# One decoder layer on eight cores: one program for all of them against two programs, four cores with two samples each and four with none

## The chip, the cores and the metric

The kernel runs on all eight cores of one Trainium2 chip. Every core executes the same compiled program on inputs of its own and there is no exchange between cores. The time is the device time of the slowest core, in microseconds (us). Cores 0 to 3 lie on one die, 4 to 7 on the other.

## What is computed

One layer of a hybrid decoder is applied to a prompt of 1024 tokens and to 8 sample sequences of 4 new tokens each (with 1024 cached tokens per sequence), D = 1024, 16 heads of 64, F = 2816. Cut to what matters:

```python
x = LN1(ALPHA * x + 0.5 * SwiGLU_1(x))
h = x @ w_in                                  # -> q | k | v | conv_in (2D) | gates (2D)
z = q @ k.T / sqrt(64) + b_sb[head]           # strictly causal: key position < query position
A = exp(log_sigmoid(z) + sum over later keys j of log_sigmoid(-z[j])) @ v
B = silu(LN(depthwise_conv31(a * sigmoid(g)))) @ w_proj_b
mix = (sigmoid(g_a) * (A @ w_proj_a) + sigmoid(g_b) * B) @ w_out
x = LN2(ALPHA * x + mix)
x = LN3(ALPHA * x + 0.5 * SwiGLU_2(x))
```

A sample's query sees its 1024 cached keys (8 pages of 128 rows, found through `page_table`) and its own new ones. Outputs are y, the new k and v and the last 30 rows of the gated conv input, for prompt and samples.

## The kernel before

All data are float32. A float32 product is made in one of two ways. The wide ones split each operand into a high part (rounded to the format fp32r) and the rest: `wh`, `wl` for a weight tile, `xa` and `xb` (index 0 high, 1 low) for activations, and each product is three matmuls, high x high, high x low and low x high. The narrow ones (`whole_linear`, L550, and L1958, L2032) multiply plain float32, and each such matmul appears in the trace as two records.

Each core owns one block of 128 prompt tokens and one sample sequence (4 new tokens), so that `NQ` = 132 token columns get the whole layer. Keys and values of the other seven blocks are computed again on every core, LN1 and first FFN included: two "near" blocks before the own one go with it (`TA` = 2 x 128 + 132 = 388 columns, tensors ending in a), and five "far" blocks are 640 columns in two chunks of `CH` = 320 (`BOTH`, tensors ending in b). Which blocks are near and far turns with the core: `order = [(c + 1 + k) % NB for k in range(NB)]`. Blocks that lie after the own one are computed too and then masked (`vis`, `mask`: a term of -2^60 on the score). All cores therefore do the same work.

The stages, in TensorE's order:

- `ffa_pe`, `downa_pe` (L630, L524 with `xa`, L651): first FFN for the 388 columns; tiles of 128x1024 weights stream through `load_tile` in the order of `stream()`; ScalarE makes the high parts (L457), VectorE or GpSimd the low ones (L462).
- `ffb_pe`: first FFN for the 640 far columns, cut into 44 slots s. In each slot stands one up tile (`upb_pe`, L524 with `xb`: per 128 rows of the contraction 3 parts x 2 chunks), and after every fourth the down product (`downb_pe`, L846). Side work is placed in the slots: 4 to 19 the own block's projections (`ka` L524 with `xa`; q, a, g and gates by `own_linear` L537 and L539; v by L992, which makes per pair of channels three blocks of 128 tokens and then one of the 4 new ones), with the depthwise convolution on VectorE (`tap`, `TAPS_EVEN`); 20 to 23 the conv norm (L570, L1172) and the scores of the sample against its cached pages (`sample_pe` L1228, new keys L1217); 24 to 27 the sample's stick-breaking chain on `zs` and `es`; 28 to 31 its values (L1256, L1268); from 32 on the near blocks' attention (`near_pe`) and the output of the sample (L1248).
- GpSimd fetches the pages with an indirect DMA each (`load_page`, L1331) into three buffers `pg` (`ASLOTS` = 3): 8 of `cache_k`, 8 of `cache_v`; a load waits until the page three before it has been used (`s_scores`, `sv_used`).
- `gap_pe`: the last down product (L1506), LN1 of the far columns (means L1512, variances L1519), three of the `pb` tiles and the first two key tiles (L1526), whose low parts VectorE writes at L1652.
- `far_pe`: the other keys (`step_pe` L1702) and the values (L1711) of the far blocks, and the far attention.
- `mix_pe`, `ff2_pe`: projections, LN2, second FFN and LN3 over the `NQ` columns (L550, L1958, L2032, L1973).

The engines run statically ordered streams that wait for each other on semaphores. SyncE only issues loads of weight tiles.

Of the kernel before, what the change touches and what calls it, by code (L numbers as in the profile page):

```python
# [8 lines left out]
ACT = mybir.ActivationFunctionType  # L9
# [6 lines left out]
P = 128  # L16
# [5 lines left out]
NQ = P + DQ  # L22
# [13 lines left out]
PAGES = 8  # L36
POOL = 80
# [190 lines left out]
def side_jobs():  # L228

    jobs = []  # L230
    for s in range(CONV_SLOT, CONV_SLOT + 2 * KB):
        jobs += [tile for tile in side_tiles(s) if tile[0] != "va"]
        if s % 4 == 3:
            jobs += [("va", s // 4 - 1, b) for b in range(NEAR + 2)]
    return jobs
# [6 lines left out]
def job_kept(job):  # L242

    if job[0] == "ka":
        return "ka_kept", job[1] + 1
    if job[0] == "va":
        return "va_kept", (NEAR + 2) * job[1] + job[2] + 1
    return "own_kept", own_number(*job) + 1


JOBS = side_jobs()
JOB_BANK = {job: 4 + n % 4 for n, job in enumerate(JOBS)}
JOB_AFTER = {job: job_kept(JOBS[n - 4]) if n >= 4 else None for n, job in enumerate(JOBS)}
# [3 lines left out]
KEYS = SEQ + DQ  # L257
# [14 lines left out]
    "own_kept", "conv_sig", "glu_done", "tap_done", "tail_saved", "q_set", "gate_done",  # L272
# [3 lines left out]
    "s_scan", "s_log", "s_a", "s_turned", "s_at", "sv_used", "om_done", "om_sum", "so_out", "so_kept",  # L276
# [12 lines left out]
def build(nc, A, O):  # L289
    with ExitStack() as top:  # L290
# [22 lines left out]
        v_new = sb("v_new", [DQ, D])  # L313
        wdw, hist = sb("wdw", [P, KB, CW]), sb("hist", [P, KB, HIST])
        avg = sb("avg", [P, P])
        ident = sb("ident", [P, P])
        smask, b_rows = sb("smask", [SROWS, DQ]), sb("b_rows", [2 * SROWS, 1])
        lnp, bgate, bdw = sb("lnp", [P, 8, KB]), sb("bgate", [P, 2 * KB]), sb("bdw", [P, KB])
        halo, iota = sb("halo", [P, 1]), sb("iota", [P, 1])
        pages_i, rows_i = sb("pages_i", [P, PAGES], I32), sb("rows_i", [P, PAGES], I32)  # L320
        b_rep, vis, carry = sb("b_rep", [P, H]), sb("vis", [P, NB]), sb("carry", [P, H])
        eps, one = sb("eps", [P, 1]), sb("one", [P, 1])
        row_sum, row_mean = sb("row_sum", [P, 2]), sb("row_mean", [P, 2])
# [21 lines left out]
        with ExitStack() as c:  # L345
            vb_all = sb("vb_all", [P, FAR, D], F32, c)
            lsq = sb("lsq", [P, KB, NQ], F32, c)
            assert FAR * D + KB * NQ <= GB
# [7 lines left out]
        with ExitStack() as c:  # L356
            zs, es = sb("zs", [SROWS, KEYS], F32, c), sb("es", [SROWS, KEYS], F32, c)
            sat = sb("sat", [P, PAGES + 1, SROWS], F32, c)
            pg = sb("pg", [P, ASLOTS, D], F32, c)
# [31 lines left out]
        with ExitStack() as c:  # L391
            clog = sb("clog", [P, 2, NQ], F32, c)
            with ExitStack() as early:
                own, glu = sb("own", [P, 3, NC], F32, early), sb("glu", [P, NC - DQ + CW - 1 + DQ], F32, early)
                taps = sb("taps", [P, 2, NC], F32, early)
            with ExitStack() as middle:
                csq = sb("csq", [P, KB // 2, NQ], F32, middle)
                sb("csq_rest", [P, 184], F32, middle)
                qsb = sb("qsb", [P, KB, SROWS + 2 * DQ], F32, middle)
            with ExitStack() as late:  # L400
# [4 lines left out]
        q_rows = qsb[:, :, :].rearrange("p e r -> p (e r)")  # L405

        CONSTS = [(avg, "c_avg"), (ident, "c_ident"), (smask, "c_smask"), (b_rows, "b_rows"),
                  (lnp, "norms"), (bgate, "gate_bias"), (bdw, "conv_bias"), (wdw, "taps"), (hist, "hist"),
# [4 lines left out]
        def place(p):  # L413
            if p < RAW:
                return raw[:, p, :]
            return w_ring[:, p - RAW, :]

        def whole(n, lo, hi):
            return place(PLACE_OF[n])[:, lo:hi]

        def high(n, lo=0, hi=D):
            return wh[:, RING_SLOT[n], lo:hi]

        def low(n, lo=0, hi=D):
            return wl[:, RING_SLOT[n], lo:hi]

        def place_free(sp, n):

            if split(n):
                if RAW_BEFORE[n] is not None:  # L430
                    sem, count = low_done(RAW_BEFORE[n])
                    sp.wait_ge(S[sem], count)
            elif n < W_TAIL:
                sp.wait_ge(S["w_used"], RING_BEFORE[n] + 1)
            elif n >= W_TAIL + len(TAIL_PLACES):
                sp.wait_ge(S["w_used"], n - len(TAIL_PLACES) + 1)
            elif PLACE_OF[n] < RAW:
                sem, count = low_done(SPLIT[-RAW + n - W_TAIL])
                sp.wait_ge(S[sem], count)
            else:  # L440
                sp.wait_ge(S["w_used"], RING_LAST[(PLACE_OF[n] - RAW) % RING] + 1)

        def load_tile(sp, n):
            place_free(sp, n)
            sp.dma_start(place(PLACE_OF[n]), A["w_tiles"][shelf_place(STREAM[n])]) \
                .then_inc(S[f"w_landed{PLACE_OF[n]}"], 16)

        def landed(eng, n):
            eng.wait_ge(S[f"w_landed{PLACE_OF[n]}"], 16 * PLACE_OF[:n + 1].count(PLACE_OF[n]))

        def high_act(act, n):

            if n < W_TAIL and split(n):
                landed(act, n)
                if RING_BEFORE[n] is not None:
                    act.wait_ge(S["w_used"], RING_BEFORE[n] + 1)
                act.copy(high(n), place(PLACE_OF[n])).then_inc(S["w_high"], 1)  # L457

        def low_part(eng, n):

            eng.wait_ge(S["w_high"], FIRST + SPLIT.index(n) + 1)
            eng.tensor_tensor(low(n), place(PLACE_OF[n]), high(n).bitcast(F32), ALU.subtract) \  # L462
                .then_inc(S[f"w_low_{LOW_BY[n]}"], 1)

        def half(h):
            return slice(h * D // 2, (h + 1) * D // 2)

        def load_half(sp, n, h):
            sp.dma_start(raw[:, n, half(h)], A["w_tiles"][shelf_place(STREAM[n])][:, half(h)]) \
                .then_inc(S[f"w_rest{n}" if h else f"w_landed{n}"], 16)  # L470

        def high_half(act, n, h):
            act.wait_ge(S[f"w_rest{n}" if h else f"w_landed{n}"], 16)
            act.copy(wh[:, n, half(h)], raw[:, n, half(h)]).then_inc(S["w_high"], 1)

        def low_half(dve, n, h):
            dve.wait_ge(S["w_high"], FIRST * h + n + 1)
            dve.tensor_tensor(wl[:, n, half(h)], raw[:, n, half(h)], wh[:, n, half(h)].bitcast(F32), ALU.subtract) \
                .then_inc(S["w_low_dve"], 1)

        dve_lows = [FIRST]

        def lows_dve(dve, end):

            for n in range(dve_lows[0], min(end, W_END)):
                if LOW_BY[n] == "dve":
                    low_part(dve, n)
            dve_lows[0] = max(dve_lows[0], end)

        def tile_ready(pe, n):  # L490
            if not split(n):
                return landed(pe, n)
            sem, count = low_done(n)
            pe.wait_ge(S[sem], count)

        highs = [FIRST]

        def highs_to(act, end):

            for n in range(highs[0], min(end, W_END)):  # L500
                high_act(act, n)
            highs[0] = max(highs[0], end)

        lows = [0]

        def lows_to(pool, end):

            for n in range(lows[0], min(end, W_END)):
                if LOW_BY[n] == "pool":
                    low_part(pool, n)  # L510
            lows[0] = max(lows[0], end)
# [3 lines left out]
        def wide_linear(pe, n, x, outs, chunks, ready=None):  # L515

            tile_ready(pe, n)
            for kb in range(KB):
                if ready:
                    sem, first = ready  # L520
                    pe.wait_ge(S[sem], first + kb + 1)
                for k, (w, part) in enumerate(((high, 0), (high, 1), (low, 0))):
                    for out, cols in zip(outs, chunks):
                        mm = pe.matmul(out, w(n, kb * P, (kb + 1) * P), x[:, part, kb, cols],  # L524
                                       start=(kb == 0 and k == 0), stop=(kb == KB - 1 and k == 2))
            return mm

        def own_linear(pe, n, bank, operand, width, ready=None):

            tile_ready(pe, n)  # L530
            out = ps[:, bank, 0:2 * width]
            for kb in range(KB):
                if ready:
                    sem, counts = ready
                    pe.wait_ge(S[sem], counts[kb])
                both = operand(kb)
                pe.matmul(out.rearrange("p (h n) -> p h n", h=2), high(n, kb * P, (kb + 1) * P), both,  # L537
                          start=(kb == 0), stop=False, skip_group_check=True)
                mm = pe.matmul(out[:, 0:width], low(n, kb * P, (kb + 1) * P), both[:, 0, :],  # L539
# [1746 lines left out]
```

## Time and profile before

| | us |
|---|---|
| median of 3 runs | 1306.04 (1305.44 to 1306.29) |
| the profiled execution, its own time | 1305.11 |
| its span, slowest core (7) | 1303.3 |
| spans of the eight cores | 1300.3 to 1303.3 |
| TensorE busy | 1286.7 (99%) |
| VectorE, ScalarE, GpSimd busy | 681.4, 487.4, 336.0 |
| DMA | 171.75 MB, mean 132 GB/s |

The profile is one execution on the slowest core. "Busy" counts only instructions that an engine executes; "x" is a count of records. The chain of waits is followed back from the last instruction.

### The profile page before, as it was taken

The numbers are of one execution on the slowest core, as the hardware profiler recorded it, in microseconds if no ns is written. First come the engines' busy times: TensorE is split into PE (matmuls) and PEld (weight loads), VectorE is DVE, ScalarE is ACT, GpSimd is POOL, SyncE is SP. The second block draws the span as 40 slices with busy tenths as digits, with TensorE's granted clock in tenths as the row PEclk, the third lists the DMA queues.
The fourth block names the chain that finished last, engine by engine and source line by source line (L and its number), as shares of the span: only waits on it lengthen the run. The fifth ranks groups of instructions, "written<-read, shape, count | busy, mean of one in ns | idle before, by whom it ended". The sixth has DMA issues, their size and how long they took to land.

```text
span 1303.3 us, 21876 instructions; the slowest of 8 cores (1300.3 to 1303.3 us)
## 1 busy us (share of the span) xinstructions
PE 1286.7 (99%) x9089; PEld 1249.3 (96%) x9089; DVE 681.4 (52%) x1153; ACT 487.4 (37%) x712; POOL 336.0 (26%) x183
## 2 busy tenths in 40 slices
PE   9999999999999999999999999999999999999997
PEld 8999999999999999999999997998998999999997
DVE  4224222223676785767851340468667877375443
ACT  5333443323454352543522422255445555301001
POOL 2655655457102001020044525213150000001000
PEclk9999999999999999999999999999999999999999
DMA  6643344342344352544474324112122212397892
GB/s 192 201 157 120 122 130 130 113 129 66 104 143 137 123 149 80 166 131 127 149 178 138 122 67 149 66 66 65 49 98 63 84 33 66 128 307 251 292 294 87
DMA packets 52345, 171.75 MB, mean 132 GB/s; under 512 B 7956, under 2 KB 10644, under 8 KB 52248
## 3 DMA queue, kind: packets, MB, share of 16 engines
q1 hardware_dynamic: 46448, 158.29, 38.8%
q0 software_dynamic: 2304, 8.39, 1.9%
q10 hardware_dynamic: 3496, 3.69, 1.4%
q8 instruction: 72, 1.18, 0.4%
q14 instruction: 25, 0.20, 0.1%
HBM read 167.92 MB, written 2.42 MB: 131 GB/s over the span
## 4 chain that ended last, share of the span: by engine, by line
PE 94%; DVE 3%; issue 1%; ACT 1%; DMA 0%; DVEq 0%; ACTq 0%
PE ps L524 39%; PE ps L846 11%; PE ps L550 8%; PE ps L651 7%; PE ps L537 4%; PE ps L1711 4%; PE ps L992 3%; PE ps L1702 3%; PE ps L2032 3%; PE ps L539 2%; PE ps L1506 1%; PE ps L1958 1%; PE ps L630 1%; PE ps L1773 1%; PE ps L1757 1%
## 5 line engine op out<-in xcount | busy, mean ns | idle before, releaser
L462 POOL TENSOR_TENSOR wl<-raw,wh 128x1024 fp32r<-128x1024 f32 x117 | 282.4, 2426 | 587.4 <-ACT wh L457 587.2
L457 ACT CAST wh<-raw 128x1024 fp32r<-128x1024 f32 x202 | 208.9, 1048 | 341.0 <-PE ps L524 123.4
L524 PE MATMUL ps<-xb,wh 128*128 128x320 f32 x1408 | 265.9, 311 | 0.0
L524 PEld LDWEIGHTS ps<-xb,wh 128*128 128x128 f32 x1408 | 220.3, 188 | 4.6 <-issue 4.0
L524 PE MATMUL ps<-xa,wh 128*128 128x388 f32 x800 | 207.0, 340 | 0.0
L524 PE MATMUL ps<-xb,wl 128*128 128x320 f32 x704 | 160.5, 309 | 0.0
L524 PEld LDWEIGHTS ps<-xa,wh 128*128 128x128 f32 x800 | 145.3, 188 | 0.0
L524 PE MATMUL ps<-xa,wl 128*128 128x388 f32 x400 | 135.3, 338 | 0.0
L462 DVE TENSOR_TENSOR wl<-raw,wh 128x1024 fp32r<-128x1024 f32 x85 | 103.2, 1223 | 38.6 <-ACT wh L457 38.4
L524 PEld LDWEIGHTS ps<-xb,wl 128*128 128x128 f32 x704 | 117.7, 188 | 0.0
L923 DVE TENSOR_TENSOR acc_b<-acc_b,ps 128x640 f32<-128x640 f32 x80 | 65.6, 821 | 98.1 <-PE ps L846 98.1
L846 PE MATMUL ps<-ghb,wh 128*128 128x320 f32 x320 | 99.4, 311 | 0.5 <-DVE acc_b L923 0.5
L846 PE MATMUL ps<-ghb,wl 128*128 128x320 f32 x320 | 98.9, 309 | 0.0
L846 PE MATMUL ps<-glb,wh 128*128 128x320 f32 x320 | 98.8, 309 | 0.0
L718 DVE SCALAR_TENSOR_TENSOR tma<-tma,ps 128x388 f32<-128x388 f32 x22 | 12.3, 559 | 145.7 <-PE ps L524 138.8
L1077 DVE SCALAR_TENSOR_TENSOR taps<-glu,wdw,taps 128x162 f32<-128x162 f32 x224 | 83.5, 448 | 0.0
L537 PE MATMUL ps<-xa,wh 128*128 128x264 f32 (+1 forms) x320 | 79.3, 338 | 0.0
L524 PEld LDWEIGHTS ps<-xa,wl 128*128 128x128 f32 x400 | 75.1, 188 | 0.0
L539 PE MATMUL ps<-xa,wl 128*128 128x132 f32 (+1 forms) x320 | 73.5, 230 | 0.0
L904 DVE SCALAR_TENSOR_TENSOR tmb<-tmb,ps 128x640 f32<-128x640 f32 x22 | 18.1, 821 | 92.5 <-PE ps L524 92.4
L699 DVE TENSOR_TENSOR acc_a<-acc_a,ps 128x388 f32<-128x388 f32 x88 | 48.2, 557 | 31.4 <-PE ps L651 31.4
L846 PEld LDWEIGHTS ps<-ghb,wh 128*128 128x128 f32 x320 | 60.1, 188 | 2.0 <-issue 1.0
(262 smaller groups left out, 2343.3 us busy)
## 6 DMA issues: line engine op xcount, KB each, us to landing
raw<-in_w_tiles SPq DMA_DIRECT2D x226, 512.0 KB, 4.0
w_ring<-in_w_tiles SPq DMA_DIRECT2D x66, 512.0 KB, 5.4
acc_b<-in_xb_t SPq DMA_DIRECT2D x8, 320.0 KB, 4.7
raw<-in_w_tiles SPq DMA_DIRECT2D x4, 256.0 KB, 7.5
acc_a<-in_xa_t ACTq DMA_DIRECT2D x4, 194.0 KB, 7.8
acc_a<-in_xa_t SPq DMA_DIRECT2D x4, 194.0 KB, 10.3
x_scratch<-cy ACTq DMA_DIRECT2D x1, 528.0 KB, 2.7
out_k_t<-ka ACTq DMA_DIRECT2D x1, 528.0 KB
```

The source lines that it names most:

```text
L457: act.copy(high(n), place(PLACE_OF[n])).then_inc(S["w_high"], 1)
L462: eng.tensor_tensor(low(n), place(PLACE_OF[n]), high(n).bitcast(F32), ALU.subtract) \
L524: mm = pe.matmul(out, w(n, kb * P, (kb + 1) * P), x[:, part, kb, cols], start=(kb == 0 and k == 0), stop=(kb == KB - 1 and k == 2))
L537: pe.matmul(out.rearrange("p (h n) -> p h n", h=2), high(n, kb * P, (kb + 1) * P), both, start=(kb == 0), stop=False, skip_group_check=True)
L539: mm = pe.matmul(out[:, 0:width], low(n, kb * P, (kb + 1) * P), both[:, 0, :], start=False, stop=(kb == KB - 1), skip_group_check=True)
L550: mm = pe.matmul(ps[:, bank, 0:NQ], whole(n, kb * P, (kb + 1) * P), x[:, kb, :], start=(kb == 0), stop=(kb == KB - 1), skip_group_check=True)
L651: mm = pe.matmul(ps[:, 4 + d % 4, 0:TA], w(n + k, d * P, (d + 1) * P), x[:, 2 * (g % 2) + k, :], start=(k == 0 and i == 0), stop=(k == 1 a ...
L699: dve.tensor_tensor(acc_a[:, d, :], acc_a[:, d, :], ps[:, 4 + d % 4, 0:TA], ALU.add) \
L846: mm = pe.matmul(ps[:, 2 * (d % 2) + c, 0:CH], w(n + k, d * P, (d + 1) * P), x[:, (2 * g + k) % 3, BOTH[c]], start=(k == 0 and i == 0), st ...
L923: dve.tensor_tensor(duo(acc_b[:, d, :]), duo(acc_b[:, d, :]), pset(d % 2), ALU.add) \
L1077: dve.scalar_tensor_tensor(out=dst, in0=src, scalar=wdw[:, i, j:j + 1], in1=dst, op0=ALU.mult, op1=ALU.add).then_inc(S["tap_done"], 1)
L1711: mm = pe.matmul(ps[:, bank, 0:2 * P], xb[:, x, kb, part * P:(part + 1) * P], w(tile, off, off + 2 * P), start=(kb == 0 and k == 0), stop= ...
```

## The change

Two programs are built from the same functions, which now stand inside `program(new, UNSEEN, ...)`: `serving = role(NEW, (True, False))` with new = 8 columns, and `prompt = role(0, (False, False))` with new = 0. Every engine reads the core's number from memory, takes it modulo 2 and branches to one of the two: even cores serve, odd ones do not. `block_of` gives the even cores blocks 0 to 3 and the odd ones blocks 4 to 7.

- A prompt core has 128 own columns (`NQ` = 128, `TA` = 384) and leaves out every part of the sample: `sample_pe` and its likes on all engines, the fourth block of v, the page loads.
- A serving core has `NQ` = 136 and `TA` = 392, and does the sample work for two sequences at once: 32 pages instead of 16 through the same three buffers, two page buffers used side by side on the two halves of the array.
- `UNSEEN` marks a chunk of far columns whose blocks all lie after the own block and are masked. For blocks 0 to 3 the first 320 far columns are such. There a serving core makes only high x high, and leaves out the two matmuls with a low part (`needed`), in L524 with `xb`, L846, L1506, L1526, L1702 and, for the first two of five blocks, L1711.
- The depthwise convolution runs over 128 columns on a prompt core (162 before) and 196 on a serving one. The serving core's history rows come by a DMA of ScalarE for each channel group (`hist_in`).
- The gap is reordered for all: the mean and the centring of the second chunk come earlier (`MEAN_BANK`), the three `pb` tiles stand after them, and the variances of the second chunk stand ahead of the key products instead of among them, with their squares in a buffer of their own (`sqb`).

The diff, cut, without regard to indentation (nearly every line moved right):

```diff
-NQ = P + DQ
+SAMPLES = 2
+NEW = SAMPLES * DQ
+NQ = P + NEW
...
+        def program(new, UNSEEN, cy, sig_a, sig_b, qt, conv_y, x1o, mixr, x2, lsq, gated_h, hidden_h,
+                    tlog, clog, csq, x1_d, acc_a, ka, sqa, gha, gla, tma, xa):
+
+            NQ = P + new
+            TA = OWN + NQ
+            NC = HIST + NQ
...
+            def needed(k, masked):
+
+                return k == 0 or not masked
...
-                    for out, cols in zip(outs, chunks):
+                        for out, cols, unseen in zip(outs, chunks, masked):
+                            if needed(k, unseen):
...
+                        if new:
                     sample_pe(pe, s)
                     near_pe(pe, s - PAIR_SLOT)
...
-                for b in range(NEAR + 2):
+                    for b in range(VALUE_BLOCKS):
...
-            if PAGE_SLOT <= s < PAGE_SLOT + PAGES // 2:
-                for r in (2 * (s - PAGE_SLOT) + ASLOTS, 2 * (s - PAGE_SLOT) + ASLOTS + 1):
+                if PAGE_SLOT <= s < PAGE_SLOT + 4:
+                    for r in range(ASLOTS + 4 * (s - PAGE_SLOT), ASLOTS + 4 * (s - PAGE_SLOT + 1)):
                     pool.wait_ge(S["s_scores"], r - ASLOTS + 1)
                     load_page(pool, r)
...
-            pb_pe(pe, PB_EARLY)
-            var(0, range(4))
-            pe.wait_ge(S["b_cent"], KB)
+                var(0, range(3))
             mean(1)
-            var(0, range(4, KB))
+                var(0, range(3, KB))
+                pb_pe(pe, PB_EARLY)
             pb_pe(pe, PB_EARLY + 1)
             pb_pe(pe, PB_EARLY + 2)
             pe.wait_ge(S["acc_b"], DONE + 2 * KB)
+                pe.wait_ge(S["b_cent"], 2 * KB)
+                var(1, range(KB))
...
-                if 2 <= kb < 6:
-                    var(1, (2 * kb - 4, 2 * kb - 3))
...
+        serving = role(NEW, (True, False))
+        prompt = role(0, (False, False))
...
+            with pe.If(pe.partition_id() % 2 < 1):
+                serving[2](pe)
+            with pe.Else():
+                prompt[2](pe)
...
+def block_of(core):
+    return core // 2 if serves(core) else CORES // 2 + core // 2
```

How TensorE's stream changes at slots 20 and 21, where conv norm and page scores stand (`pg` holds a page, `qsb` the spread queries, `csq` squares of the conv output, `cy` that output). Before:

```order
L524 MATMUL ps<-xb,wh 128x320 x4
L524 MATMUL ps<-xb,wl 128x320 x2
L570 MATMUL ps<-cy,avg 128x132 x8
L1228 MATMUL ps<-pg,qsb 64x128 x16
...
L1172 MATMUL ps<-csq,avg 128x132 x4
L1217 MATMUL ps<-ka,qsb 64x4 x8
L1228 MATMUL ps<-pg,qsb 64x128 x16
```

In the half of the change that a prompt core runs:

```order
L560 MATMUL ps<-xb,wh 128x320 x4
L560 MATMUL ps<-xb,wl 128x320 x2
L606 MATMUL ps<-cy,avg 128x128 x8
...
L1237 MATMUL ps<-csq,avg 128x128 x4
L560 MATMUL ps<-xb,wh 128x320 x4
```

The sample's matmuls are gone and the up tiles follow the norm directly. In the half of a serving core (`sat` holds the second sample's queries here):

```order
L560 MATMUL ps<-xb,wh 128x320 x3
L560 MATMUL ps<-xb,wl 128x320
L606 MATMUL ps<-cy,avg 128x136 x8
L1296 MATMUL ps<-pg,qsb 64x128
L1296 MATMUL ps<-pg,sat 64x128
...
L1237 MATMUL ps<-csq,avg 128x136 x4
L1284 MATMUL ps<-ka,qsb 64x8
L1284 MATMUL ps<-ka,sat 64x8
```

An up tile has four matmuls for each 128 rows instead of six, and each page position is taken by two samples in turn.

TensorE in the gap, from the last down product to the first key product. Before:

```order
L1506 MATMUL ps<-ghb,wl 128x320
L550 MATMUL ps<-conv_y,w_ring 128x132 x8
L1519 MATMUL ps<-tmb,avg 128x320 x4
L1512 MATMUL ps<-tmb,avg 128x320
L1519 MATMUL ps<-tmb,avg 128x320 x4
L550 MATMUL ps<-conv_y,w_ring 128x132 x16
L1526 MATMUL ps<-xb,wh 128x320 x2
```

In the change (the prompt half):

```order
L1588 MATMUL ps<-ghb,wl 128x320
L1603 MATMUL ps<-tmb,avg 128x320 x3
L1595 MATMUL ps<-tmb,avg 128x320
L1603 MATMUL ps<-tmb,avg 128x320 x5
L586 MATMUL ps<-conv_y,w_ring 128x128 x24
L1603 MATMUL ps<-sqb,avg 128x320 x8
L1611 MATMUL ps<-xb,wh 128x320 x2
```

The eight variances of the second chunk moved ahead of the keys, and the `pb` tiles stand together between the two groups.

## Rows read from the trace of the kernel before

**Rows 1.** The page: head and busy time of each engine.

```profile
span 1303.3 us, 21876 instructions; the slowest of 8 cores (1300.3 to 1303.3 us)
PE 1286.7 (99%) x9089; PEld 1249.3 (96%) x9089; DVE 681.4 (52%) x1153; ACT 487.4 (37%) x712; POOL 336.0 (26%) x183
```

**Rows 2.** The chain in order of time: start, length in us, what; wide products.

```profile
54.07 17.00 PE ps L524 x96
314.39 14.08 PE ps L524 x96
350.24 11.29 PE ps L524 x72
365.69 7.08 PE ps L524 x48
378.33 11.34 PE ps L524 x72
406.48 11.30 PE ps L992 x96
```

**Rows 3.** The same chain, slots 20 to 32.

```profile
676.72 7.04 PE ps L524 x48
685.78 1.90 PE ps L1228 x32
687.68 7.24 PE ps L524 x48
695.81 0.97 PE ps L1217 x15
732.08 28.16 PE ps L524 x192
760.94 14.28 PE ps L846 x96
782.26 1.86 PE ps L1256 x4
784.12 1.87 PE ps L1268 x8
834.62 1.77 PE ps L1248 x15
```

**Rows 4.** The same chain, plain float32 products.

```profile
987.60 1.08 PE ps L1519 x4
1184.37 3.60 PE ps L550 x32
```

**Rows 5.** Timeline of the gap: start, length, engine, what, idle before.

```profile
984.70 0.53 PE L1526 MATMUL ps<-xb,wh 128*128 128x320 f32 x2 [0.56 <-DVE xb L1652]
997.71 0.56 PE L1526 MATMUL ps<-xb,wh 128*128 128x320 f32 x2 [1.42 <-DVE xb L1652]
```

**Rows 6.** Transfers: the smallest constant, and the page loads of L1331.

```profile
halo<-in_halo SPq DMA_DIRECT2D x1, 0.5 KB, 2.1
...
L1331 POOL DMA_INDIRECT pg<-in_cache_k,rows_i x8: 937/949/1826, 663.5 to 708.9; - x8
DMA to landing us min/median/max: 3.9/5.1/14.7
```

**Rows 7.** Windows: length, PE, PEld, DVE, ACT, POOL busy (x), clock, DMA.

```profile
417.78:499.40 81.62, 81.62 (x594) 80.90 (x594) 57.58 (x113) 33.34 (x42) 7.24 (x3) 1.00 0.43 130
867.07:959.27 92.20, 90.06 (x651) 83.64 (x650) 65.83 (x97) 45.53 (x67) 22.25 (x10) 1.00 0.21 75
1010.50:1139.50 129.00, 127.86 (x1059) 120.74 (x1057) 85.45 (x99) 66.90 (x107) 3.25 (x7) 1.00 0.24 77
1174.68:1290.80 116.12, 116.11 (x1028) 116.12 (x1029) 53.65 (x94) 10.71 (x31) 3.51 (x7) 1.00 0.78 250
```

**Rows 8.** Windows of TensorE alone, near the start: length, busy (x), clock, DMA.

```profile
10.28:13.90 3.62, 3.62 (x13) 0.53 0.88 273
```

More of the change, by code:

```diff
@@ L233, in side_jobs @@
         if s % 4 == 3:
-            jobs += [("va", s // 4 - 1, b) for b in range(NEAR + 2)]
+            jobs += [("va", s // 4 - 1, b) for b in range(value_blocks(new))]
     return jobs
@@ L443, in load_tile @@
[L443 to L457, printed above, removed]
@@ L472, in high_half @@
[L472 to L488, printed above, removed]
@@ L490, in tile_ready @@
[L490 to L511, printed above, removed]
@@ L528, in own_linear @@
[L528 to L539, printed above, removed]
-                               start=False, stop=(kb == KB - 1), skip_group_check=True)
-            mm.then_inc(S["w_used"], 1)
@@ new lines, in gap_pe @@
+                tile_ready(pe, n)
+                tile_ready(pe, n + 1)
+                pe.wait_ge(S["prod_lo"], 2 * FT)
+                pe.wait_ge(S["silu_done"], 2 * FT)
+                pe.wait_ge(S["prod_done"], 2 * FT)
+                for c in range(2):
+                    for d in range(KB):
+                        down(c, d)
+                        if c and d == 4:
+                            pe.wait_ge(S["az_done"], H)
+                            pe.wait_ge(S["pb_done"], PB_EARLY)
+                            mean(0)
@@ new lines, in keep_warm, with centre_rows @@
+            def keep_warm(pe, times, bank):
+                for _ in range(times):
+                    pe.matmul(ps[:, bank, 0:KB * 30], avg[:, :], wdw[:, :, :].rearrange("p e c -> p (e c)")[:, 0:KB * 30], start=True, stop=True)
+            def centre_rows(dve, what, t):
+                n, k = PLACE[what, t], t if what == "out" else KB + t
+                landed(dve, n)
+                total, mean = row_sum[:, k % 2:k % 2 + 1], row_mean[:, k % 2:k % 2 + 1]
+                dve.tensor_reduce(total, whole(n, 0, D), mybir.AxisListType.X, ALU.add).then_inc(S["row_sum"], 1)
+                dve.wait_ge(S["row_sum"], k + 1)
+                dve.tensor_scalar(mean, total, 1.0 / D, None, ALU.mult).then_inc(S["row_mean"], 1)
+                dve.wait_ge(S["row_mean"], k + 1)
+                dve.tensor_scalar(whole(n, 0, D), whole(n, 0, D), mean, None, ALU.subtract).then_inc(S["row_cent"], 1)
@@ L2158, in _ @@
+            with act.Else():
+                prompt[3](act)
         @block.vector
         def _(dve):
[L2160 to L2165 removed]
+            with dve.If(dve.partition_id() % 2 < 1):
+                serving[4](dve)
+            with dve.Else():
+                prompt[4](dve)
 def shape_constants():
     i = np.arange(P)
[L2170 to L2171 removed]
+    new = np.arange(NEW)
```

3087 lines of the change are left out of this document (1607 added, 1480 removed).

## Prediction

> **What bounds the kernel.** I read the busy times first: TensorE works 1286.7 of 1303.3 us, VectorE 52%, the others less, on eight cores that differ by 3 us [rows 1]. A kernel like this gets shorter only where TensorE gets less work. So I then read the chain of waits, which runs through TensorE almost without a break, and took from it what each kind of matmul costs as a piece's length over its count, because the durations of single records overlap. Wide matmuls: 17.00/96 = 177 ns at 388 columns, 14.08/96 = 146.7 at 320, 11.30/96 = 117.7 at 256 [rows 2], so 0.45 ns per column. A plain float32 record at 132 columns: 3.60/32 = 112.5 ns [rows 4].
>
> After the change the time is the larger of two, that of a prompt core and that of a serving core. I work out both against the profiled execution of 1305.1 us, which is 0.9 us under the median of the runs; over the change of some 40 us that is nothing.
>
> **A prompt core: sample work removed.** All of it lies on TensorE's path, with no idle time around it. The fourth value block is a quarter of four pieces of 11.30: 11.3 us [rows 2]. Page scores: four pieces of 1.90, 7.6; new keys 0.97; the nine transposes are what lies between the end of the four up tiles (732.08 + 28.16 = 760.24) and the next down product at 760.94, 0.7; values 1.86 + 4 x 1.87 = 9.3; output 1.77 [rows 3]. Together 31.6. A wide piece that follows a plain one starts 0.2 us late (7.24 against 7.04, 14.28 against 14.08 [rows 3]); seven such changes go, 1.4. Sum 33.0 us. What they cover: nothing waits that I can find. VectorE, the next busiest in the conv slots, has 57.6 us of work in 81.6 [rows 7], and its taps shrink from 162 to 128 columns while TensorE's share shrinks by 4.4.
>
> **A prompt core: narrower products.** (a) 1776 matmuls (1056 up, 528 down, 192 `ka`) go from 388 to 384 columns, 4 x 0.45 ns each: 3.2 us. (b) The own projections are 320 pairs. In the pair 324 + 162 columns, 16 pairs take 365.69 - 361.53 = 4.16 us, 260 ns; at 264 + 132, 24 pairs take 378.33 - 372.77 = 5.56, 232 ns [rows 2]. The first matmul by its columns is 148 or 121 ns, so the second takes 111 or 112 whatever its width: it is at a floor, that of loading 128 columns of weights. Only the first gains, 8 columns each: 1.2 us. (c) Some 1504 plain records (960 of L550, 352 of L2032, 128 of L1958, 64 in the norms) go from 132 to 128. By columns, (1.08/4 us - 112.5 ns)/188 = 0.84 ns per column [rows 4], 3.4 ns each, 5.1 us. But 112.5 is suspiciously near the floor of (b): if that holds here the gain is 0 to 1.5 ns each, 0 to 2.3 us. I take 3.6, halfway, and keep 0 and 5.1.
>
> The Trainium skill, "TensorE: Matmul & The Clock Gate", section "LDWEIGHTS (loading the stationary operand)", puts a weight load at its columns divided by 1.2 in ns, 107 ns for 128 columns. An estimate by that page leaves the load below the 109 that 128 plain columns need, so (c) would be 5.1 and the time 1.5 lower; the 111 of (b) speaks for a slightly higher floor.
>
> **The gap, on all cores.** TensorE waits 0.56 and 1.42 us there for `xb` [rows 5]. After the change the mean of the second chunk comes when its sums are ready, its squares are done while the `pb` tiles run, and the eight variances (8 x 0.54 us) run without a wait before the keys. Stepping through the order with these durations, the keys start about 4.3 us later than at 984.7 but are not interrupted by the variances, the second chunk's `xb` is then ahead of TensorE (the wait of 1.42 goes), and the first far step starts some 2.4 us earlier. Bounds: 3.5 earlier, or 1 later if ScalarE, which now has two casts ahead of the first rstd, is late.
>
> **The head.** Every engine now reads its core's number by two dependent loads from memory and jumps. No row shows this. Below, it costs 0.1 us; above, two transfers of the smallest kind in series and the fetch of the code at the new place, 3 x 2.1 = 6.3 [rows 6]. I take 4, near the two loads; nothing covers it, since the first weights are issued behind it.
>
> The Trainium skill, "Runtime: NRT & Kernel Launch", sections "The ~15µs preamble/postamble breakdown" and "Instruction fetch mechanics", gives about 1.3 us for such a register load from memory and says that a taken branch out of the fetched window stalls for a fetch. By an estimate from that page the head costs 2.6 us and one fetch, about what I take; it speaks against the change only at this size.
>
> Sum for a prompt core: 1305.1 - 33.0 - 3.2 - 1.2 - 3.6 - 2.4 + 4.0 = **1265.7**.
>
> **A serving core.** Removed: a third of the far products, 704 of L524, 320 of L846, and 32 + 32 + 96 of L1506, L1526 and L1702, 1184 x 146.7 ns = 173.7; and of 480 at L1711 two thirds of two fifths, 128 x 117.7 = 15.1. Together 188.8. Added: four more columns, as above with the sign turned, 9.4, and the second sample, 16.0 (scores 7.6, new keys 1.0, values 7.4 [rows 3]). With head and gap: 1305.1 - 188.8 + 25.4 + 4.0 - 2.4 = 1143 of work and old waits. New waits: (1) Pages. 16 K and 16 V loads pass through three buffers, four per slot; one load in each of eight slots is issued only when the page pair before it is scored, so TensorE waits for 0.95 + 5.1 us [rows 6], about 6.1, eight times: 49. (2) After such a wait the clock may fall: after the start TensorE ran 3.6 us at 0.53 of full rate [rows 8], its level of 1.2 GHz, and lost 1.7; eight times, 14. (3) VectorE. A conv group falls from 81.6 to 67.5 on TensorE against 57.6 + 2 on VectorE; the near slots of 92.2 (five up tiles, two down products) to 71 against 65.8; the far stage of 129.0 to 100 against 85.5 [rows 7]. These come close, so I add 5 per group and 20 for the rest, 40. Sum about **1246**, 20 below the prompt core.
>
> DMA: the densest stage moves 250 GB/s at a share of 0.78 [rows 7]; a prompt core asks for at most 3% more there, and the serving cores are through it earlier.
>
> **Rivals.**
> - *Serving cores set the time.* The mechanism is (1) to (3); they must add 123 us instead of 103. For it: all three kinds lie on one chain, and page loads took up to 14.7 us [rows 6]. Against: the work is 120 us less than a prompt core's. Time 1268 to 1288.
> - *The prompt cores find a new wait* where the sample's matmuls stood between a norm's steps, or the head costs over 6. Each handover of the norm is still covered by an up tile of 7 us, which speaks against. Time 1273 to 1283.
> - *Slower than before.* The three page buffers serialise fully: each of 26 loads behind the first three of K and of V is waited for, 26 x (0.95 + 5.1 + 0.3) = 165 us, and the bursts and up tiles between them run at half rate, about 30 more. A serving core then takes 1143 + 165 + 30 = 1338. It decides from 163 us of waits on; against it, an up tile of 4.7 us stands in each slot and two loads of four are issued ahead.
> - *The split does not do what it says*: if odd cores still carried the sample in some part (v block, waits for it), the time stays near 1297. The order shows no such matmul in their half, so I give it next to nothing.
> - *All narrow terms at their best* (c = 5.1, head 1, gap 3.5): 1260.
>
> **How the numbers follow.** Forecast as summed, 1260 to 1272: 0.66. Serving cores set it: 0.14. New waits or a dear head on prompt cores: 0.10. Below 1260: 0.05. Slower by the pages: 0.03, no change 0.02. A measurement of this kernel tells 0.2% from no change, 2.6 us. The likeliest is 1266. The range 1257 to 1284 takes in the bounds of head, gap and (c) (all against: 1265.7 + 3.6 + 3.4 + 2.3 = 1275) and most of the serving rival. Faster 0.95, same 0.02, slower 0.03.
>
> **What would show it.** The slowest core should be odd, with no record of pages, TensorE busy 98% or more and all odd cores within 3 us; even cores should end 10 to 40 us earlier, with eight waits of about 6 us for `pg` and a clock below 1.00 there. Pieces: 48 up matmuls of `xb` still 7.04 on an odd core and 32 of them 4.7 on an even one; 96 at 384 columns 16.8; 32 plain records 3.5 (3.60 would mean the floor). The first load should be issued about 4 us into the span. I am wrong if an even core is the slowest, if odd cores show TensorE waits over 20 us in all, or if the plain products do not move and the head is over 6.

## The result and the profile after

The changed kernel takes 1303.6 us (median of 20 runs) against 1306.45 before: a ratio of 0.9973 [0.9963, 0.9982]. That is a gain of 0.3% where 3% was forecast. In some executions one die shows a lower clock and is several per cent slower; the ratios and the means below leave these out. The profiled execution took 1303.65, and its cores tell at once what happened. The prompt cores (odd) are near the forecast, the serving cores (even) are the slowest:

```profile
core 6: 1301.5 us, clock 0.946
core 7: 1271.6 us, clock 0.996
```

The page of the slowest core, a serving one, has the busy times and the chain by engine. TensorE is busy 91% of the span, and it has 64% of the chain, where it had 94% before (the last line here is from the kernel before).

```profile
PE 1178.7 (91%) x7953; PEld 1123.9 (86%) x7953; DVE 695.0 (53%) x1155; ACT 484.9 (37%) x713; POOL 351.4 (27%) x199
...
PE 64%; DVE 16%; DMA 9%; issue 4%; ACT 4%; POOL 2%; POOLq 0%; DVEq 0%; ACTq 0%
```

```profile
PE 94%; DVE 3%; issue 1%; ACT 1%; DMA 0%; DVEq 0%; ACTq 0%
```

**Where a serving core's 188.8 us went.** Core 6 in the kernel before was busy 1284.3 us on TensorE in a span of 1301.1. Less 188.8 and with 25.4 more it should be busy 1120.9 (an estimate, by the matmul costs of the rows). It is busy 1178.7, which is 57.8 more for the same matmuls: they ran at a lower clock, 0.946 in the mean. And it idles 122.8 us where it idled 16.8: 106 more. 1301.1 - 163.4 + 57.8 + 106.0 = 1301.5. The waits of TensorE in core 6 (line, what for: us in total, times, longest) make up 112.6 of the idle time; the same list of the kernel before sums to 10.3.

```profile
PE ps L1296 <- DMA pg<-in_cache_k,rows_i: 20.1, 4, 5.5
PE ps L1339 <- DMA pg<-in_cache_v,rows_i: 19.2, 4, 5.2
PE ps L560 <- DVE wl L490: 11.8, 4, 4.3
PE ps L1795 <- ACT vb_all L1816: 11.7, 4, 4.0
PE ps L1035 <- DVE wl L490: 10.6, 6, 3.6
PE ps L1468 <- ACT ea L1496: 7.3, 5, 2.5
```

Core 6 is at the upper end of what serving cores do. From one execution to the next their spans lie between 1289 and 1305 us (mean 1296), those of prompt cores between 1267 and 1272. In the profiled execution the waits are not what differs: on the four serving cores they sum to 112.4 to 114.3, while TensorE is busy 1169.0 to 1178.7. So against the same 1120.9 the clock's part is 48 to 58, and a difference between single serving cores of two runs can be off by some 5 us.

The eight page waits stand where they were forecast. The chain of core 6 through one slot (start, length, what) shows one, and the clock's part in it:

```profile
704.15 5.18 PE ps L560 x32
709.34 1.95 PE ps L1296 x32
711.28 0.22 issue
711.50 5.12 DMA pg<-in_cache_k,rows_i
716.62 0.14 issue
716.75 3.68 PE ps L1296 x32
720.43 10.27 PE ps L884 x64
```

The same 32 matmuls take 1.95 us before the wait and 3.68 behind it (3.6 to 3.7 behind seven of the eight waits, 2.97 behind the first), and the windows (length, PE, PEld, DVE, ACT, POOL busy, clock, DMA) give the clock of each piece: 1.00, 0.84 over the wait, then 0.50 of the full rate, which is 1.2 GHz.

```profile
709.34:711.28 1.94, 1.89 (x32) 1.65 (x32) 0.82 (x1) 1.83 (x3) 0.00 (x0) 1.00 0.85 256
711.28:716.75 5.47, 0.00 (x0) 0.03 (x1) 0.00 (x0) 4.36 (x9) 1.89 (x2) 0.84 0.75 243
716.75:720.43 3.68, 3.68 (x33) 3.35 (x33) 0.00 (x0) 0.00 (x0) 0.00 (x0) 0.50 0.10 40
```

The Trainium skill, "TensorE: Matmul & The Clock Gate", section "HAM oscillation — how this bites in real kernels", describes a kernel in which a wait for a DMA before each group of matmuls is enough to drop TensorE to half rate; the 0.50 agrees.

**The conv slots.** The same two views for a stretch from one down product of the slots to the next: 77.3 us in core 6 (forecast 72.5, of which 67.5 work), 78.45 without a gap in core 7, where it was 81.62 before [rows 7]. Core 6 and then core 7:

```profile
407.34:484.68 77.34, 72.68 (x498) 71.45 (x498) 59.56 (x113) 33.10 (x42) 7.50 (x3) 0.93 0.45 139
```

```profile
419.35:497.80 78.45, 78.45 (x571) 78.45 (x570) 54.86 (x107) 32.87 (x41) 7.19 (x3) 1.00 0.43 135
```

Within that stretch the chain of core 6 leaves TensorE and passes in turn through the taps, a weight tile's low part, its transfer, its high part, and a history load:

```profile
418.75 3.35 DVE taps L1127 x10
...
423.13 3.41 DVE wl L490 x3
...
426.57 4.58 DMA raw<-in_w_tiles
...
431.17 1.06 ACT wh L485
...
432.74 3.72 DMA glu<-in_hist
...
437.30 2.73 DVE taps L1127 x9
```

**A prompt core.** Core 7's chain: 96 wide matmuls at 384 columns take 16.83 (17.00 at 388 [rows 2]), 32 plain ones 3.57 (3.60 [rows 4]); and its first weight tile is asked for at 5.78, so that the first wide product starts at 17.76 where it started at 9.14 before. Before, that load was issued at 0.75 and took 6.50. So of the 8.6 us some 5.0 lie ahead of the load and 3.6 in its longer transfer.

```profile
2.22 3.56 issue
5.78 10.09 DMA raw<-in_w_tiles
...
17.76 10.81 PE ps L666 x48
...
62.18 16.83 PE ps L560 x96
...
1153.00 3.57 PE ps L586 x32
```

### The profile page after: what moved, and what is told of

Same layout as the page of the kernel before. It is cut to its first block, busy times and chain, and to the rows that moved or that the text cites. A ratio compares the mean times of both kernels' runs of the same rounds, so it can differ in the third digit from the quotient of the medians.

```text
span 1301.5 us, 19659 instructions; the slowest of 8 cores (1267.6 to 1301.5 us)
## 1 busy us (share of the span) xinstructions
PE 1178.7 (91%) x7953; PEld 1123.9 (86%) x7953; DVE 695.0 (53%) x1155; ACT 484.9 (37%) x713; POOL 351.4 (27%) x199
## 4 chain that ended last, share of the span: by engine, by line
PE 64%; DVE 16%; DMA 9%; issue 4%; ACT 4%; POOL 2%; POOLq 0%; DVEq 0%; ACTq 0%
PE ps L560 21%; PE ps L586 8%; PE ps L884 7%; PE ps L687 7%; DVE taps L1127 5%; PE ps L1035 4%; DMA raw<-in_w_tiles 3%; DVE wl L490 3%; PE ps L2117 3%; DMA glu<-in_hist 2%; PE ps L1795 2%; PE ps L1339 2%; PE ps L1296 2%; DMA pg<-in_cache_k,rows_i 1%; DMA pg<-in_cache_v,rows_i 1%
## 5 line engine op out<-in xcount | busy, mean ns | idle before, releaser
L560 PE MATMUL ps<-xa,wh 128*128 128x392 f32 x800 | 208.1, 341 | 0.0
L560 PE MATMUL ps<-xa,wl 128*128 128x392 f32 x400 | 135.8, 340 | 0.0
L560 PE MATMUL ps<-xb,wl 128*128 128x320 f32 x352 | 112.6, 320 | 0.0
L1127 DVE SCALAR_TENSOR_TENSOR taps<-glu,wdw,taps 128x196 f32<-128x196 f32 x224 | 92.8, 488 | 0.0
L573 PE MATMUL ps<-xa,wh 128*128 128x272 f32 (+1 forms) x320 | 80.5, 340 | 0.0
L575 PE MATMUL ps<-xa,wl 128*128 128x136 f32 (+1 forms) x320 | 74.3, 232 | 0.0
L560 PEld LDWEIGHTS ps<-xb,wl 128*128 128x128 f32 x352 | 70.2, 199 | 0.0
L735 DVE TENSOR_TENSOR acc_a<-acc_a,ps 128x392 f32<-128x392 f32 x88 | 48.4, 561 | 31.6 <-PE ps L687 31.6
L586 PE MATMUL ps<-x,w_ring 128*128 128x136 f32 x512 | 62.6, 280 | 0.2 <-ACT x L644 0.2
L586 PEld LDWEIGHTS ps<-x,w_ring 128*128 128x128 f32 x512 | 61.0, 190 | 0.5 <-issue 0.5
```

The source lines that it names most:

```text
L586: mm = pe.matmul(ps[:, bank, 0:NQ], whole(n, kb * P, (kb + 1) * P), x[:, kb, :], start=(kb == 0), stop=(kb == KB - 1), skip_group_check=True)
L735: dve.tensor_tensor(acc_a[:, d, :], acc_a[:, d, :], ps[:, 4 + d % 4, 0:TA], ALU.add) \
L1127: dve.scalar_tensor_tensor(out=dst, in0=src, scalar=wdw[:, i, j:j + 1], in1=dst, op0=ALU.mult, op1=ALU.add).then_inc(S["tap_done"], 1)
```

## The experiments

All ratios are to the kernel before, run beside each on the same chip. The last four (e10, e11, e10 again, e12) ran on chips where the kernel before takes 1328 and prompt cores show a clock of 0.98 instead of 0.997; of those only ratios and differences among them count.

**e1, the head by itself.** The program of before, unchanged, stands in both branches of a choice by core number.

```diff
+            with pe.If(pe.partition_id() % 2 < 1):
+                pe_all(pe)
+            with pe.Else():
+                pe_all(pe)
```

> The kernel before, with its one program written twice, once in each branch of the test on the core's number. No work differs between cores. Theory (the jump to the second program costs, the one to the first hardly): in the changed kernel the first load was issued at 2.31 us on an even core and at 5.78 on an odd one, against 0.75 before, and the first wide matmul started at 9.09, 17.76 and 9.14. So even cores should span about 1303 to 1305 us, odd ones about 1312, and the time 1313, ratio 1.006. Rival (the late start of the odd cores comes from something else in their program, or from all cores loading at once): even and odd within 2 us of each other, at 1304 to 1308.

1315.0 us, ratio 1.007 [1.005, 1.009]. Even cores 1303.7 to 1304.4, odd ones 1308.6 to 1310.5, against 1300.3 to 1303.3: about 2 us for the core that falls through to the first program and 7 to 8 for the one that jumps to the second. The head is dear, and only behind the jump.

**e2, the gap by itself.** The kernel before with the reordered gap only.

```diff
-            pb_pe(pe, PB_EARLY)
-            var(0, range(4))
+            var(0, range(3))
             mean(1)
-            var(0, range(4, KB))
+            var(0, range(3, KB))
+            pb_pe(pe, PB_EARLY)
...
```

> The kernel before with one piece of the change alone: the reordered gap between the blocks' two halves (variances after the pb tiles, second chunk's mean in a bank of its own). My prediction gave it 2.4 us of gain, between 3.5 and -1. If that holds, about 1303.5 us against 1305.9 of before, ratio 0.998, the keys start about 4 later and the first far step 2.4 earlier. The rival: the new order costs as much in late casts as it saves in waits, ratio 1.000 +-0.0005, the first far step at the same time.

1303.6 against 1305.9, ratio 0.9982 [0.9972, 0.9992]. From the down product (960.55) to the end of the first keys (1004.46) it takes 43.9 us, 46.2 before (959.27 to 1005.48): 2.3 us. This part is as forecast.

**e3, histories ahead.** The load of a channel group's history rows waits for the taps of the group before, since it lands in their buffer. Here it goes into two small buffers a group ahead, and VectorE copies it.

```diff
-                    act.wait_ge(S["tail_saved"], 16 * i)
-                    act.wait_ge(S["tap_done"], TAPS_DONE * i)
-                    act.dma_start(new_rows[:, :, 0:HIST], A["hist"][:, i, :, :])
+                    for n in range(i + 1 if i else 0, min(i + 2, KB)):
+                        act.dma_start(past[:, n % 2, :, :], A["hist"][:, n, :, :])
...
```

> The changed kernel, with the history rows of a serving core loaded one channel group ahead into a small double buffer and copied from there by VectorE, instead of loaded between ScalarE's sigmoid and the taps. Same result. Theory A (VectorE waits for that transfer, and through it the low parts, the next weight loads and TensorE wait): the eight waits of about 4.4 us each are on the chain, so even cores get some 25 to 35 us shorter, from 1301 to 1266 to 1276, and a conv group of four slots falls from 77.3 to 69 us. The time is then 1273 to 1278. Rival B (VectorE has slack there, the conv slots are slow by the weight loads or the clock): even cores lose less than 8 us, 1293 or more.

1291.8, ratio 0.9905 [0.9873, 0.9937]; even cores 1283.7 to 1289.5, about 10 earlier (9 over all executions). Between the two theories: a stretch between the down products falls from 77.3 to 73.2 to 76.2, not to the 67.5 of TensorE's work. The history load was one link of that chain and not the whole. It stood on the chain with some 4 us for each of eight channel groups, but without it TensorE's waits are only 4 us shorter in core 6 (112.6 to 108.6), so something else there ends nearly as late. The rest of the 10 is busy time, 6 in the mean of the four serving cores, which is within the scatter of the clock's part.

**e4, pages once.** All but the first three of the 32 page loads are left out, so every page product reads those three pages; the sample attention computes something else, with the same instructions.

```diff
-                            pe.wait_ge(S[f"page_in{page_slot(r)}"], 16 * (r // ASLOTS + 1))
+                            pe.wait_ge(S[f"page_in{page_slot(r)}"], 16)
...
-                        load_page(pool, r)
```

> The changed kernel, in which a serving core loads only the first three pages and scores and sums all 32 from these three buffers, with every other instruction in place. It leaves out 29 of the 32 page loads, so the samples' outputs are not the reference's. Theory C (the page waits cost their own length and in addition a low clock after each): TensorE's waits for pages, 20.1 + 19.2 us, go, and the granted clock of these slots rises from 0.84 and 0.81 to above 0.95, which gives back another 10 to 15; even cores fall from 1301 to 1247 to 1252, and the odd ones set the time, 1272 to 1274. Rival D (only the waits count, clock is low for other reasons): even cores at 1262. Rival E (the waits cover for something that is late anyway): even cores above 1275.

1273.3, ratio 0.9749 [0.973, 0.9769]; the time is now that of the odd cores (1267.5 to 1270.8). Core 6 ends at 1235.5, 66.0 earlier, of which 39.3 are the waits; its TensorE busy time falls from 1178.7 to 1150.8, 27.9 for the same matmuls. Over all executions even cores end 57 earlier, and in the mean of the profiled four the busy time falls by 21.5 for 39.4 of waits. So each microsecond of page wait cost another 0.5 to 0.7 in clock.

**e5, both.** e3 and e4 in one kernel (the same page loads left out).

> Both of the edits above together: history one group ahead, and three page loads instead of 32 (29 left out). If A and C both hold and are independent, even cores lose 30 + 52 us and end near 1220, and what is still above the 1143 us of forecast work (about 77) is clock, near and far slots. If the two overlap, even cores end above 1235. The time is that of the odd cores, 1272 to 1274, in both cases; it should not change against the run with the pages alone.

1272.8, ratio 0.9744 [0.9725, 0.9764]; even cores 1224.3 to 1231.7. Core 6 ends 73.5 earlier than in the change: 66.0 and 13.5 for each alone. In the mean of all even cores and executions it is 69 against 57 and 9. So the two add up. About 85 us over my 1143 remain, with no page and no history wait.

**e6, idle filled.** Twelve matmuls that nobody reads run while TensorE waits for a slot's second page pair.

```diff
+                        if page & 1:
+                            fill(pe, 12)
...
```

> The changed kernel, with 12 matmuls of 240 columns into an unused part of a bank before each slot's second page pair, where TensorE of a serving core idles (eight idle stretches of 4.9 on average, 39.3 us in all in core 6). Their results are used by nobody. Theory C (an idle TensorE loses clock, and the page bursts and up tiles after it run at half rate: 3.68 for 32 page matmuls against 1.95 before the wait): the dummies fill most of a wait, the bursts after it take 1.9 to 2.2 again, the granted clock of the even cores rises from 0.95 to 0.96 or more, and the even cores end 8 to 18 us earlier, 1279 to 1291, the time about 1285. Rival D (the clock falls for another cause than the idle stretch, or the dummies are longer than what is left of the wait): even cores 1297 to 1310, bursts still 3.7.

1286.2, ratio 0.9852 [0.9837, 0.9868]; even cores 1279.0 to 1283.4. The page is still as late, but the burst behind it runs at full rate:

```profile
700.47 1.95 PE ps L1304 x32
702.42 0.22 issue
702.64 5.14 DMA pg<-in_cache_k,rows_i
707.78 0.14 issue
707.92 1.97 PE ps L1304 x32
709.89 9.62 PE ps L884 x64
```

Work that does nothing gained 17 us. Here, then, the idle time is the cause of the lower clock, not something that comes with it.

**e7, nothing skipped.** The serving cores do all the products again that the change lets them leave out.

```diff
-        serving = role(NEW, (True, False))
+        serving = role(NEW, (False, False))
```

> The changed kernel, with the serving cores doing again all the products on blocks that the change lets them skip (the same outputs; odd cores as in the change). By my sum this puts 188.8 us of TensorE work back. Theory E (what a serving core lost beyond its pages, some 100 us over my 1143 of work, are waits for VectorE, ScalarE, weight and history loads that the thinned TensorE work no longer covers): they are covered again, and the even cores end at 1365 to 1395, 65 to 95 later and not 189. Rival F (the loss is in the second sample itself and its pages, whatever TensorE does beside it): the even cores end at 1450 to 1490.

1382.9, ratio 1.0588 [1.0571, 1.0605]; even cores 1379.0 to 1381.1. Core 6: 188.8 us of products are back and cost 77.9. What it still waits for is nearly the pages alone:

```profile
PE ps L1296 <- DMA pg<-in_cache_k,rows_i: 18.4, 4, 5.3
PE ps L1339 <- DMA pg<-in_cache_v,rows_i: 18.3, 4, 5.1
PE ps L658 <- POOL single L2213: 2.8, 1, 2.8
```

All waits are 45.0 (112.6 in the change), and TensorE is busy 1323.6, 13.9 over the 1309.7 that its matmuls took before, not 57.8. So of the 188.8 us that the skip takes away, 67.6 turned into waits and 43.9 into a lower clock, and what is left of it is 77.9 (0.6 lies between the records; 83 by the means of all executions). With the skip's work in place eight page waits cost 14 in clock, as I had put them, if the 1309.7, which is my sum, is right.

**e9, one sample's page after the other.** e3's kernel, with the page products ordered by sample, so that a buffer comes free one burst sooner.

```diff
                         for k in range(SAMPLES):
                             pe.wait_ge(S[f"page_in{page_slot(r)}"], 16 * (r // ASLOTS + 1))
-                        for e in range(KB):
-                            for k in range(SAMPLES):
+                            for e in range(KB):
...
```

> The changed kernel with the history loads of e3_hist_ahead (a group ahead, into buffers of their own) and the pages of the two samples scored one after the other instead of side by side. The first page's buffer comes free one burst sooner (0.95 us), and the next one's matmuls lie within the wait for the second. Theory: each of the eight waits falls from about 4.9 to 2 to 4 and the clock falls less, so the even cores end 10 to 20 earlier than the 1287 of e3_hist_ahead, at 1267 to 1277, near the 1270 of the odd cores, the time 1272 to 1278. Rival: the waits are set by the transfer alone (from issue to landing 5), not by the order of scoring; even cores 1283 to 1290 as in e3_hist_ahead.

1274.8 and 1277.1 in two executions; these are too few for a ratio. Even cores 1268.9 to 1275.0 in the profiled one, about 14 earlier than in e3. The eight waits of core 6 sum to 20.9, against 40.0 in e3. The order of use mattered and not only the transfer. It has a price: the 16 matmuls of one page alone take 1.89 us (below, e10), nearly as long as the 32 of two pages side by side, 1.95. TensorE is busy 1172.3 in core 6 against 1169.3 in e3, though its clock rose from 0.958 to 0.971. The gain is that this work now stands where TensorE had waited.

**e10, all three repairs.** e9 with eight filling matmuls before each slot's fourth page.

> The changed kernel with three repairs for its serving cores: histories a group ahead, the two samples' pages scored one after the other, and 8 unused matmuls of 240 columns ahead of each slot's fourth page (190 ns each at full rate, 366 at half). In e9_hist_single the pages still cost waits of 20.9 us in core 6. Theory (idle TensorE loses clock, as e6_filled showed): filled, the even cores end 4 to 10 earlier than the 1265 to 1275 of e9_hist_single, at 1258 to 1268, now ahead of the odd ones, and the time is set by the odd cores at 1268 to 1271: 1271.5 to 1273.5 us. Rival: the waits are short enough now, filling buys nothing, 1275 to 1278.

Ratio 0.9738 [0.9723, 0.9754], on a chip with 1328 before; a repeat gave 0.9749 [0.973, 0.9768] (below). On a chip of 1306 that ratio is about 1272 (an estimate). The changed kernel had 0.9973. Even and odd cores end together, 1288.1 to 1291.3 and 1281.8 to 1288.5: on this slower chip the even ones did not come out ahead, which I had expected. e9 ran on another chip, so what the filling adds to it is not shown apart. The chain of core 6 has no page wait left in the slot; the eight filling matmuls (L1284) are 16 records of 215 ns, which the expectation had as 190 at full rate:

```profile
691.64 4.89 PE ps L561 x32
696.53 4.62 PE ps L1304 x48
701.15 3.44 PE ps L1284 x16
704.59 1.89 PE ps L1304 x16
```

**e11, programs swapped.** The prompt program stands first, the serving one behind the jump.

```diff
-            with pe.If(pe.partition_id() % 2 < 1):
-                serving[2](pe)
+            with pe.If((pe.partition_id() + 1) % 2 < 1):
+                prompt[2](pe)
...
```

> e10_all_three with the two programs written in the other order: the prompt cores' program stands first and the serving cores' behind the jump. In e1_split_same the core behind the jump paid about 7 us and the first one about 1.5. Theory: the first load of an odd core is issued at about 2.3 instead of 5.8, its first wide matmul comes at 9 to 10 instead of 17.8, and it ends 6 to 8 earlier, at 1261 to 1264; the even cores pay it instead, 6 to 8 later, and end at 1265 to 1275. The time is then 1268 to 1277, set by the even cores: near e10_all_three. Rival: the 7 us belong to the odd cores (their place on the chip) and not to the second program; odd cores stay at 1268 to 1271 and even ones at 1258 to 1268.

Ratio 0.9776 [0.9761, 0.9792]. Odd cores 1277.2 to 1280.5, in the mean 7.8 earlier than in e10; even ones 1294.4 to 1298.1, 6.3 later. The head belongs to the second program and not to the cores. Core 7's first wide product now starts at 8.97:

```profile
2.77 6.20 PE ps L659 x16
8.97 8.41 PE ps L667 x48
```

**e12, thinner taps, and its base.** What was still open is the rest of the serving cores' waits: does VectorE set the pace of the conv slots, or do the weight tiles?

```diff
                 else:
+                    if new:
+                        src, dst = glu[:, j:j + 64], taps[:, j % 2, 0:64]
                     dve.wait_ge(S["tap_done"], tap0 + j - 1)
```

> The kernel of e10_all_three once more, as the base for e12_thin_taps. Its chip ran the kernel before at 1328, so its absolute spans can't stand beside the others. Its ratio of 0.974 should repeat; on a chip that runs the kernel before at 1306 that is 1272, with even cores at 1258 to 1270 and odd ones at 1267 to 1271.

> e10_all_three with the 224 tap operations (28 of the 31 per channel group, on the serving cores) over 64 columns instead of 196; so the convolution of serving cores is left undone beyond its first 64 columns but for three taps. From 196 to 128 columns a tap operation fell from 415 to 344 ns, 1.04 ns per column; 64 columns save 137 ns each, 3.8 us per channel group, 7.7 per stretch between two down products of the conv slots (78.45 on an odd core, about 74 on an even one of e10_all_three, where TensorE has 67.5 of work). Theory V (my term 3: VectorE sets the pace there): the stretches fall to 68 to 71 and the even cores end 12 to 25 earlier. Rival W (the weight tiles' transfers and high parts set it, which the chain shows between the taps at 3.5 to 5.0 each): 73 to 75 each, even cores less than 6 earlier.

The base: ratio 0.9749, even cores 1285.6 to 1292.6. With thin taps: 0.9692 [0.9671, 0.9713], even cores 1257.0 to 1265.0, in the mean 29.7 earlier, more than my theory gave. In core 6 it is 27.6, of which 18.6 are waits and 8.2 busy time. Three stretches of core 6, of the base and then with thin taps:

```profile
407.16:479.90 72.74, 68.82 (x498) 67.54 (x498) 59.62 (x115) 32.76 (x42) 7.52 (x3) 1.00 0.45 148
479.90:554.28 74.38, 69.99 (x498) 68.90 (x498) 59.63 (x115) 32.94 (x42) 7.56 (x3) 0.98 0.45 144
554.28:629.12 74.84, 70.04 (x498) 68.97 (x498) 59.61 (x115) 32.96 (x42) 7.60 (x3) 0.98 0.45 143
```

```profile
401.61:469.56 67.95, 67.95 (x499) 67.29 (x498) 52.22 (x115) 33.16 (x42) 7.47 (x3) 1.00 0.51 158
469.56:537.53 67.97, 67.97 (x499) 67.31 (x498) 52.13 (x115) 33.17 (x42) 7.48 (x3) 1.00 0.51 158
537.53:605.50 67.97, 67.97 (x498) 67.31 (x498) 52.17 (x115) 33.25 (x42) 7.48 (x3) 1.00 0.51 157
```

7.4 us less on VectorE, and TensorE runs there without a gap: 67.96, near the 67.5 of my sum. Its waits for low parts made by VectorE (`wl`) fall from 16.7 in the base to 0.9 in core 6. The weight transfers on the chain are thus followers, as late as VectorE lets the buffers go. In the base VectorE was busy only 59.6 of 73 to 75 us, and still set the pace.

## Why the prediction was wrong, step by step

The forecast, 1266 with a range to 1284, missed. The step that failed is the serving core's sum, 1246, in two of its terms; it came out at 1301.5 in span. The first rival had the right core and mechanism, but its time (1268 to 1288) and its chance (0.14) were too low.

- **Work of a serving core (1143).** Right. The conv stretch of e12 takes 67.96 against 67.5, the up tiles 4.71 for 32, and a page position of two samples 1.95.
- **Page waits (49).** The count is right and the size a little high: 39.3, eight waits of 4.5 to 5.5 instead of 6.1. The order in which two samples' pages are used set half of that (e9).
- **Clock (14).** Mis-sized: 57.8 in core 6, 48 or more in the others. I priced the time after one page wait by the start of the kernel [rows 8]. Eight such waits alone do cost 13.9 (e7), but with the skip the up tiles between them are shorter and there are some sixty microseconds of other waits, and these cost clock too: 27.9 of it went with the pages in core 6 (e4; 21.5 in the mean of four). That the rest belongs to the other waits is my reading; no run took them all away.
- **VectorE and the rest (40).** Mis-sized: 112.6 less 39.3 of pages less the 10.3 of before is 63. Of these, 22.0 are for low parts that VectorE makes late (`wl`), 17.9 for ScalarE's `vb_all` and `ea`, and the other 23 are many short ones. I read "57.6 + 2 of 67.5" [rows 7] as room, and the 59.6 was right to a tenth. But three engines hand each other small buffers there, and at 88% of TensorE's time VectorE was late in places: a run of taps holds back the low part of a weight tile, and with it TensorE. The history load that the change put on the same chain is left out of my sum; a serving core ends about 10 earlier without it, but only 4 of these are waits (e3).
- **Prompt core (1265.7, or 1263.9 in span).** 1267.6 to 1271.6, mean 1269.5. (a) 16.83 for 96, as forecast. (c) 3.57/32 = 111.6 ns each, 1.4 us and not 3.6: the floor of (b), which I had named as a bound. Gap 2.3 for 2.4. Head 8.6 at core 7 and not 4: the mis-sized term. The removed sample work needs nothing that hid behind it: TensorE's waits at core 7 are 18.0 against 10.0, and 11.5 of them are the head's. With these, core 7 is 1263.9 + 4.6 + 2.2 + 0.1 = 1270.8 against 1271.6.
- **Head on a serving core.** 0 to 2 us and not 4.
- **Slower by the pages.** The buffers did not serialise fully: eight waits, and not 26.

What I wrote would show me wrong (an even core the slowest, plain products hardly moving, the head over 6) all came. The Trainium skill, "Runtime: NRT & Kernel Launch", section "Instruction fetch mechanics", says that a taken branch to code that has not been fetched waits for the fetch. The program behind the jump does start its first wide product 5.6 to 8.7 us later (e1, e11, the change), well over the size that I took; that the fetch is the reason, and why the first load then takes longer, no run shows.

Open: why ScalarE is late for `ea` in the near blocks' attention and for `vb_all` in the values of the far blocks (19 us of waits, also in e12) was not tried by itself; e7 shows only that the skipped products had covered them. How much of the clock's loss each short wait causes was not separated either.

## What to carry to other kernels

Where work is taken from the engine that bounds the kernel, its gain ends at the pace of the next engine in each stage, and that pace is not its busy share: engines that feed each other through few buffers can fall behind well below full (here at 80%). A piece on the chain is not worth its length either: the history loads stood there with about 4 us each, and moving them ahead took 4 us off all the waits together. An idle bounding engine pays twice when its clock falls with idleness; a cheap test is to fill the wait with unused work. When roles are split, compute both roles' chains with equal care, since the one that received the extra loads is the likelier to be last; here three small repairs of it (load earlier, use one buffer at a time, fill the wait) turned 0.3% into 2.6%.

## What was unexpected of the hardware

- The first wide product of the program behind the jump comes 5.6 us (e1) to 8.7 us (the change) later than that of the first one. Both have the core's number by 2.2 us, but on core 7 the first weight load is issued at 5.78 and takes 10.09 to land; in the kernel before it was issued at 0.75 and took 6.50.
- Filling the page waits with unused matmuls made the kernel 17 us faster.
- The four serving cores of one execution have waits that agree within 2 us, and still TensorE is busy 1169.0 on one and 1178.7 on another, at clocks of 0.957 and 0.946.
- On chips where the kernel before takes 1328, prompt cores have a clock of 0.98 throughout. In e10 serving cores end there with the prompt cores, not ahead; whether they lose more on such a chip is not shown, since e10 ran on no other.
